# Order of work inside one step of the stick-breaking attention: logits, sigmoids and scan put ahead of the other units' work

## The chip, the cores and the metric

The kernel runs on one core of one Trainium2 chip. The metric is the device time of one execution in microseconds (us). Within a core the engines named here work in parallel, each through its own list of instructions: PE (TensorE, matrix products and transposes), ACT (ScalarE, functions and copies), DVE (VectorE, elementwise work and scans), POOL (GpSimd, here mostly issues DMAs) and SP (issues DMAs). They meet only at semaphores.

## What is computed

The program runs two transformer layers over 512 tokens of width 1024. The change lies in the attention of the first one, which has 16 heads of width 64:

```python
for blk in range(L // SB_BLOCK):            # 4 blocks of 128 queries
    logits = einsum('bqhd,bkhd->bhqk', q[blk], k[:kend]) * scale
    mask = ki < qi
    log_fail = where(mask, log_sigmoid(-logits), 0.0)
    between = cumsum(log_fail, reverse) - log_fail
    w = where(mask, exp(log_sigmoid(logits) + between), 0.0)
    out = einsum('bhqk,bkhd->bqhd', w, v[:kend])
```

So a weight is sigmoid(logit) times the product of sigmoid(-logit') over all keys between it and the query.

## The kernel before, in words

**Units.** One head times one block of 128 queries is a unit: 64 units, numbered u = 4·head + block. Unit u has keys in 1, 2, 3 or 4 blocks of 128 (u mod 4 = 0, 1, 2, 3), so it is 128, 256, 384 or 512 columns wide. All matrix work is done on numbers split into a rounded high part and a remainder (fp32r), so that two or three passes give nearly full precision.

**The way of one unit.** Logits on PE (two matmuls and a masking one of bf16, `cstb`) go to bank 4 or 5. ACT makes two sigmoids from them (L1863, L1864). DVE runs one multiply-add scan over them from the last key to the first (L2692), which gives a running sum whose steps are handled by differences of the values. PE transposes the result, one 128x128 block at a time (L1568), into bank 6 or 3. ACT copies it rounded (L1853, the high part), DVE subtracts (L2677, the remainder). After every second unit PE sums these with the values in `summed` (4 matmuls for the first two units of a head, 8 for the last two) into bank 7. After a head's second pair ACT copies half of the bank out (L1846) and DVE adds the other half (L2671).

**Steps.** The code spreads a unit over steps. In step u each engine does in its `stick(u)`: for unit u the logits, sigmoids and scan; for unit u - 2 the transposes, rounding and remainder (`SB_LAG` = 2); for unit u - 3, where that is odd, the sums. `stick` also carries small preparations for the next head: ACT rounds its keys and queries in three pieces (`stack`, L1826, L1828, L1830, in steps with u mod 4 = 0, 1, 2) and its values (`round_values`, L1840, u mod 4 = 3); DVE makes the remainders (L2652 in u mod 4 = 1, L2655 in u mod 4 = 3, L2697 after it), and in steps 4 to 7 takes differences of values (L2661).

**The order of the work.** It is written out: the list STEPS is walked by every engine, and in this stage one attention step alternates with one slice of a large product (`gemm`, 6 matmuls of 512 columns: the gates and the output projection of the other branch). Eight slices make one block of weights. With a block go, always at the same places of eight steps: two roundings of weights on ACT (L1657, after slices 0 and 2), two remainders on DVE (L2088, after slices 2 and 4), one sigmoid on ACT (L1681, after slice 3) and one product on DVE (L2146, after slice 7). So the pattern repeats every eight steps, that is every two heads. The last three steps have no unit of their own and lie in the next stage.

Inside a step the kernel before does the old units first. On PE: sums of u - 3, transposes of u - 2, logits of u, then the slice. On ACT: the copy out of bank 7, the rounding of u - 2, the sigmoids of u, `stack`. On DVE: the addition from bank 7, the remainder of u - 2, the remainder of `stack`, the scan of u.

The waits that matter: the sums of a pair wait for the remainders of both of its units (`s_wTlo`), the transposes of v for the scan of v and for the remainder of v - 2, the logits of u for the sigmoids of u - 2, the sigmoids of u for its logits and for the scan of u - 2, the scan of u for its sigmoids and for the transposes of u - 3.

Of the kernel before, what the change touches and what calls it, by code (L numbers as in the profile page):

```python
# [23 lines left out]
ALU = mybir.AluOpType  # L24
ACT = mybir.ActivationFunctionType
# [6 lines left out]
P = 128  # L32
T = 512
D = 1024
NT = T // P
# [11 lines left out]
SH = 16  # L47
# [14 lines left out]
SB_LAG = 2  # L62
# [609 lines left out]
BANKS_TURNED = (6, 3)  # L672
# [60 lines left out]
def emit(nc, dram, spill, sums, wide_sums, out):  # L733
    ctx = ExitStack()
    with ctx:
# [43 lines left out]
        bank = [ctx.enter_context(nc.psum_tensor(f"bank{i}", [P, 512], F32)) for i in range(8)]  # L779

        ident = cst[:, CST.at("ident")]
# [54 lines left out]
        sb_w = mem(56, [3, T])  # L836
        sb_wT_hi = mem(64, [NT, 2 * P], rounded_arena)
# [3 lines left out]
        def sb_wT_lo(h):  # L841
            return mem(24 if h < SH // 2 else 72, [NT, 2 * P], rounded_arena)
# [237 lines left out]
        def value_head(u):  # L1080

            if u == 0:
                return 0
            return u // NT + 1 if u % NT == NT - 1 and u // NT + 1 < SH else None
# [111 lines left out]
        def _(pe):  # L1196
            def mm(o, lhsT, rhs, start, stop, **kw):
                return nc.tensor.matmul(o, lhsT, rhs, start=start, stop=stop, **kw)  # L1198
# [357 lines left out]
                                .then_inc(s_aux, 1)  # L1556

            def stick(u):
                v = u - SB_LAG - 1
                if 0 <= v < SH * NT and v % 2:  # L1560
                    summed(*divmod(v, NT))
                v = u - SB_LAG
                if 0 <= v < SH * NT:
                    pe.wait_ge(s_scan, v + 1)
                    if v >= 2:
                        pe.wait_ge(s_wTlo, v - 1)
                    for kb in range(v % NT + 1):
                        last = nc.tensor.transpose(bank[BANKS_TURNED[v % 2]][:, P * kb:P * kb + P], sb_w[:, v % 3, P * kb:P * kb + P], ident)  # L1568
                    last.then_inc(s_tr, 1)
                if u < SH * NT:  # L1570
                    h, qt = divmod(u, NT)
                    kend = P * (qt + 1)
                    if u >= 2:
                        pe.wait_ge(s_sig, u - 1)
                    if qt == 0:
                        pe.wait_ge(s_khi, 3 * (h + 1))
                        pe.wait_ge(s_klo, 2 * (h + 1))
                    ps = bank[BANK_LOGITS + u % 2]
                    if u == 0:
                        need_split(max(SPLITS.index(x) for x in SPLITS if x[:2] == ("turn", "y")) + 1)  # L1580
                    queries = q_hilo[:, h % 2, P * qt:P * qt + P]
                    mm(ps[:, 0:kend], queries, k_hihi(h)[:, 0:kend], True, False)
                    mm(ps[:, 0:kend], queries, k_lo[:, h % 2, 0:kend], False, False)
                    mm(ps[:, kend - P:kend], identb, strict, False, True).then_inc(s_qk, 1)

            def summed(h, qt):

                pe.wait_ge(s_wT, NT * h + qt + 1)
                pe.wait_ge(s_wTlo, NT * h + qt + 1)
                if qt == 1:  # L1590
                    pe.wait_ge(s_vlo, h + 1)
                    if h == 1:
                        pe.wait_ge(*end_sem("v"))
                    if h >= 1:
                        pe.wait_ge(s_o, h)
                out_ = bank[BANK_STICK]
                passes = [(kb, half) for half in (sb_wT_hi, sb_wT_lo(h)) for kb in range(qt + 1)]
                passes.append(passes.pop(qt + 1))
                for n, (kb, half) in enumerate(passes):
                    first = P if kb == qt else 0  # L1600
                    last = mm(out_[:, P * (qt - 1) + first:P * qt + P], values_of(h)[:, kb, :], half[:, kb, first:2 * P],
                              n == 0, n == len(passes) - 1)
                last.then_inc(s_pv, 1)
# [35 lines left out]
        def _(act):  # L1639
# [180 lines left out]
            def stack(h, i):  # L1820
                own, other = head_rows(h)
                if h >= 2 and i == 0:
                    act.wait_ge(s_qk, NT * (h - 1))
                    act.wait_ge(s_klo, 2 * (h - 1))
                if i == 0:
                    A(k_hihi(h)[own, :], kf[own, h // 2, :], ACT.Copy).then_inc(s_khi, 1)  # L1826
                if i == 1:
                    A(k_hihi(h)[other, :], kf[own, h // 2, :], ACT.Copy).then_inc(s_khi, 1)  # L1828
                if i == 2:
                    A(q_hilo[own, h % 2, :], qf[own, h // 2, :], ACT.Copy).then_inc(s_khi, 1)  # L1830
# [11 lines left out]
            def stick(u):  # L1842
                h = summed_head(u)
                if h is not None:
                    act.wait_ge(s_pv, 2 * h + 2)
                    A(qf[HD * (h % 2):HD * (h % 2) + HD, h // 2, :], bank[BANK_STICK][HD:P, :], ACT.Copy).then_inc(s_orest, 1)  # L1846
                v = u - SB_LAG
                if 0 <= v < SH * NT:
                    kend = P * (v % NT + 1)
                    act.wait_ge(s_tr, v + 1)  # L1850
                    if v >= 2 and v % 2 == 0:
                        act.wait_ge(s_pv, v // 2)
                    A(sb_wT_hi[:, 0:v % NT + 1, P * (v % 2):P * (v % 2) + P],  # L1853
                      bank[BANKS_TURNED[v % 2]][:, 0:kend].rearrange("p (a b) -> p a b", b=P), ACT.Copy).then_inc(s_wT, 1)
                if u < SH * NT:
                    kend = P * (u % NT + 1)
                    act.wait_ge(s_qk, u + 1)
                    if u >= 2:
                        act.wait_ge(s_scan, u - 1)
                    if u == 0:  # L1860
                        act.wait_ge(s_dv, 1)
                    ps = bank[BANK_LOGITS + u % 2]
                    A(sb_sig[:, u % 2, 0:kend], ps[:, 0:kend], ACT.Sigmoid, scale=SCALE)  # L1863
                    A(sb_fail[:, u % 2, 0:kend], ps[:, 0:kend], ACT.Sigmoid, scale=-SCALE).then_inc(s_sig, 1)  # L1864
                    if u % NT < 3 and u // NT + 1 < SH:
                        stack(u // NT + 1, u % NT)
                if value_head(u) is not None:
                    round_values(value_head(u))

# [196 lines left out]
        def _(dve):  # L2066
# [598 lines left out]
            def stick(u):  # L2665
                h = summed_head(u)
                if h is not None:
                    rows_ = slice(HD * (h % 2), HD * (h % 2) + HD)
                    sums = bank[BANK_STICK]
                    dve.wait_ge(s_orest, h + 1)  # L2670
                    v.tensor_tensor(qf[rows_, h // 2, :], sums[0:HD, :], qf[rows_, h // 2, :], ALU.add).then_inc(s_o, 1)  # L2671
                o = u - SB_LAG
                if 0 <= o < SH * NT:
                    cols = slice(P * (o % 2), P * (o % 2) + P)
                    n = o % NT + 1
                    dve.wait_ge(s_wT, o + 1)
                    v.tensor_tensor(sb_wT_lo(o // NT)[:, 0:n, cols], bank[BANKS_TURNED[o % 2]][:, 0:P * n].rearrange("p (a b) -> p a b", b=P),  # L2677
                                    f32(sb_wT_hi[:, 0:n, cols]), ALU.subtract).then_inc(s_wTlo, 1)
                if NT <= u < 2 * NT:
                    steps_of_values(1, u - NT)  # L2680
                if u < SH * NT:
                    kend = P * (u % NT + 1)
                    if u % NT in (1, 3) and u // NT + 1 < SH:
                        stack(u // NT + 1, u % NT // 2)
                    if u == 0:
                        v.memset(zerob[:, :], 0.0).then_inc(s_zero, 1)
                    dve.wait_ge(s_sig, u + 1)
                    if u >= 3:
                        dve.wait_ge(s_tr, u - 2)
                    w = sb_w[:, u % 3, 0:kend]  # L2690
                    fail, sig = sb_fail[:, u % 2, 0:kend], sb_sig[:, u % 2, 0:kend]
                    v.tensor_tensor_scan(w[:, ::-1], fail[:, ::-1], sig[:, ::-1], 0.0, ALU.mult, ALU.add)\  # L2692
                        .then_inc(s_scan, 1)
                h = value_head(u)
                if h is not None:
                    dve.wait_ge(s_vhi, h + 1)
                    v.tensor_tensor(values_of(h)[:, :, HD:P], vt[:, :, HD * h:HD * h + HD], f32(values_of(h)[:, :, 0:HD]),  # L2697
                                    ALU.subtract).then_inc(s_vlo, 1)
# [275 lines left out]
```

## Time and profile before

| what | us |
|---|---|
| median of 3 runs | 1345.43 |
| the three runs | 1337.17, 1345.43, 1345.51 |
| the profiled execution, its own time | 1339.36 |
| its span in the trace | 1337.5 |
| PE busy in the span | 1315.6 (98%) |
| DVE busy | 896.6 (67%) |
| ACT busy | 685.1 (51%) |
| the attention stage, first to last scan (starts) | 303.6 to 463.4 |

The profiled execution is 6 us below the median of the runs. Matmuls are pipelined and their ends are modelled in the trace, so the distance from the start of one to the start of the next tells more than the busy time: a matmul that had to wait starts late. In the timeline each row has the start, the busy time, the engine, the line, what is written and read, and in brackets the idle time ahead of it and what ended that.

### The profile page before, as it was taken

Reading aid. Unit: us, or ns where it says so; the run is one execution under the profiler, and the core shown is the slowest. Engines: PE = TensorE matmul, PEld = TensorE weight load, DVE = VectorE, ACT = ScalarE, POOL = GpSimd, SP = SyncE. Lnnn points to the kernel's source line nnn. Section 1 sums busy time; section 2 is a strip of 40 time slices with the busy share of each in tenths; the row PEclk is TensorE's granted clock in tenths of the full one; section 3 lists DMA queues with packets and bytes.
Section 4 is the critical chain, followed back from the end, with each engine's and each line's share of the span. In section 5 each row is a group of like instructions: output and inputs, shape, how many; then the busy total and the mean of one; then the engine's idle time right before and its main releaser. Section 6 shows DMA issues by size and latency. Waiting matters only on the chain. (4 is left out here: it accounts for less than half of the span.)

```text
span 1337.5 us, 19852 instructions
## 1 busy us (share of the span) xinstructions
PE 1315.6 (98%) x7533; PEld 1117.4 (84%) x7533; DVE 896.6 (67%) x1433; ACT 685.1 (51%) x1263; POOL 141.5 (11%) x166
## 2 busy tenths in 40 slices
PE   9999999999999999999999999999999999999998
PEld 7888888887777788888788877888779998999896
DVE  5786654458888744443648977657558877787777
ACT  6454442458788643233526356664245654554453
POOL 0025310000000001110010021121110110000000
PEclk9999999999999999999999999999999999999999
DMA  5223113334554369882161278788995998555554
GB/s 171 79 79 95 63 64 105 100 110 148 121 129 98 106 221 239 215 215 95 63 207 54 80 173 173 173 158 162 278 240 168 298 261 265 189 189 185 183 167 168
DMA packets 60448, 210.20 MB, mean 157 GB/s; under 512 B 6724, under 2 KB 8132, under 8 KB 60098
## 3 DMA queue, kind: packets, MB, share of 16 engines
q1 hardware_dynamic: 41602, 142.86, 32.1%
q0 software_dynamic: 18176, 65.02, 23.1%
q10 hardware_dynamic: 576, 1.05, 0.3%
q8 instruction: 61, 1.00, 0.3%
q14 instruction: 33, 0.27, 0.1%
HBM read 201.57 MB, written 69.21 MB: 202 GB/s over the span
## 5 line engine op out<-in xcount | busy, mean ns | idle before, releaser
L1657 ACT ACTIVATE whi<-wraw 128x1024 fp32r<-128x1024 f32 (+1 forms) x184 | 190.8, 1049 | 204.5 <-PE bank L1198 97.0
L1198 PE MATMUL bank<-a_hi,whi 128*128 128x512 f32 (+1 forms) x800 | 290.4, 363 | 1.0 <-DVE arena L2274 0.5
L2088 DVE TENSOR_TENSOR wlo<-wraw,whi 128x1024 fp32r<-128x1024 f32 (+1 forms) x184 | 223.3, 1223 | 101.4 <-ACT whi L1657 97.8
L1198 PE MATMUL bank<-a_hi,wlo 128*128 128x512 f32 (+1 forms) x800 | 280.2, 350 | 0.0
L1198 PE MATMUL bank<-a_lo,whi 128*128 128x512 f32 (+1 forms) x800 | 279.3, 349 | 0.0
L1198 PEld LDWEIGHTS bank<-a_hi,whi 128*128 128x128 f32 x800 | 151.9, 190 | 20.0 <-issue 2.9
L1198 PEld LDWEIGHTS bank<-a_hi,wlo 128*128 128x128 f32 x800 | 151.3, 189 | 20.6
L1198 PEld LDWEIGHTS bank<-a_lo,whi 128*128 128x128 f32 x800 | 151.7, 190 | 18.7 <-issue 1.7
L1198 PE MATMUL bank<-arena 128*128 128x128 f32 (+6 forms) x1012 | 139.5, 288 | 2.8 <-DVE arena L2701 1.1
L1198 PEld LDWEIGHTS bank<-arena 128*128 128x128 f32 (+1 forms) x1012 | 123.8, 190 | 12.6 <-issue 5.3
L1198 PE MATMUL bank<-whi,a_hi 128*128 128x512 f32 x288 | 114.9, 399 | 1.4 <-DVE wlo L2088 0.7
L1198 PE MATMUL bank<-rounded_arena,whi 128*128 128x256 f32 x640 | 114.3, 281 | 0.4 <-ACT plain_a L1775 0.4
L1198 PE MATMUL bank<-whi,a_lo 128*128 128x512 f32 x288 | 112.4, 390 | 0.0
L1198 PE MATMUL bank<-wlo,a_hi 128*128 128x512 f32 x288 | 112.2, 390 | 0.0
L1198 PEld LDWEIGHTS bank<-rounded_arena,whi 128*128 128x128 f32 x640 | 98.1, 188 | 0.8 <-ACT whi L1657 0.5
L1198 PE MATMUL bank<-rounded_arena,wlo 128*128 128x256 f32 x320 | 89.8, 281 | 0.0
L1657 ACT ACTIVATE whi<-arena 128x1024 fp32r<-128x1024 f32 (+1 forms) x58 | 58.3, 1027 | 60.8 <-PE bank L1198 52.9
L2088 DVE TENSOR_TENSOR wlo<-arena,whi 128x1024 fp32r<-128x1024 f32 (+1 forms) x58 | 67.4, 1184 | 12.5 <-ACT whi L1657 12.5
L1198 PEld LDWEIGHTS bank<-whi,a_hi 128*128 128x128 f32 x288 | 54.1, 188 | 13.5 <-issue 1.6
L1198 PE MATMUL bank<-whi,b_hi 128*128 128x512 f32 x152 | 60.3, 397 | 4.3 <-DVE wlo L2088 4.2
L1198 PE MATMUL bank<-rounded_arena 128*128 128x256 f32 (+3 forms) x320 | 62.4, 315 | 2.0 <-DVE rounded_arena L2677 0.5
L1198 PEld LDWEIGHTS bank<-whi,a_lo 128*128 128x128 f32 x288 | 54.0, 188 | 11.4
(303 smaller groups left out, 2318.4 us busy)
## 6 DMA issues: line engine op xcount, KB each, us to landing
wraw<-in_wblk SPq DMA_DIRECT2D x128, 512.0 KB, 4.4
wide_sums<-in_wides POOLq DMA_DIRECT2D x60, 512.0 KB, 8.1
sums<-in_quarters POOLq DMA_DIRECT2D x30, 512.0 KB, 7.7
arena<-wide_sums SPq DMA_DIRECT2D x21, 512.0 KB, 4.6
wide_sums<-wide_sums POOLq DMA_DIRECT2D x20, 512.0 KB, 6.2
wraw<-wide_sums SPq DMA_DIRECT2D x19, 512.0 KB, 5.1
wraw<-in_wides SPq DMA_DIRECT2D x17, 512.0 KB, 5.1
arena<-in_wides SPq DMA_DIRECT2D x13, 512.0 KB, 5.5
```

The source lines that it names most:

```text
L1198: return nc.tensor.matmul(o, lhsT, rhs, start=start, stop=stop, **kw)
L1657: A(whi[n % 2][:, cols], tile, ACT.Copy).then_inc(s_hi, 1)
L2088: v.tensor_tensor(wlo[n % 2][:, cols], raw_of(n, i)[0], f32(whi[n % 2][:, cols]), ALU.subtract).then_inc(s_lo, 1)
```

## The change

In all three `stick` functions (PE, ACT, DVE) the part for unit u is moved ahead of the parts for the older units. No instruction is added, taken away or changed, and no wait either. Two pieces stay at the very front of their engines' steps, ahead of the moved part: ACT's copy out of bank 7 and DVE's addition from it.

```diff
@@ PE, stick(u)
-                v = u - SB_LAG - 1
-                if 0 <= v < SH * NT and v % 2:
-                    summed(*divmod(v, NT))
-                v = u - SB_LAG
-                if 0 <= v < SH * NT:
-                    pe.wait_ge(s_scan, v + 1)
...
                 if u < SH * NT:
                     h, qt = divmod(u, NT)
...
                     mm(ps[:, kend - P:kend], identb, strict, False, True).then_inc(s_qk, 1)
+                v = u - SB_LAG - 1
+                if 0 <= v < SH * NT and v % 2:
+                    summed(*divmod(v, NT))
+                v = u - SB_LAG
+                if 0 <= v < SH * NT:
+                    pe.wait_ge(s_scan, v + 1)
+                    if v >= 2:
+                        pe.wait_ge(s_wTlo, v - 1)
+                    for kb in range(v % NT + 1):
+                        last = nc.tensor.transpose(bank[BANKS_TURNED[v % 2]][:, P * kb:P * kb + P], sb_w[:, v % 3, P * kb:P * kb + P], ident)
+                    last.then_inc(s_tr, 1)
@@ ACT, stick(u): from ahead of the sigmoids and stack to behind them
+                v = u - SB_LAG
+                if 0 <= v < SH * NT:
+                    kend = P * (v % NT + 1)
+                    act.wait_ge(s_tr, v + 1)
+                    if v >= 2 and v % 2 == 0:
+                        act.wait_ge(s_pv, v // 2)
+                    A(sb_wT_hi[:, 0:v % NT + 1, P * (v % 2):P * (v % 2) + P],
+                      bank[BANKS_TURNED[v % 2]][:, 0:kend].rearrange("p (a b) -> p a b", b=P), ACT.Copy).then_inc(s_wT, 1)
@@ DVE, stick(u): from ahead of stack and the scan to behind them
+                o = u - SB_LAG
+                if 0 <= o < SH * NT:
+                    cols = slice(P * (o % 2), P * (o % 2) + P)
+                    n = o % NT + 1
+                    dve.wait_ge(s_wT, o + 1)
+                    v.tensor_tensor(sb_wT_lo(o // NT)[:, 0:n, cols], bank[BANKS_TURNED[o % 2]][:, 0:P * n].rearrange("p (a b) -> p a b", b=P),
+                                    f32(sb_wT_hi[:, 0:n, cols]), ALU.subtract).then_inc(s_wTlo, 1)
```

In the order below, `rounded_arena<-bank` are the roundings and remainders of transposed units, `arena<-arena` of DVE the scans, and the widths tell the unit. DVE in two steps with u mod 8 = 2 and 3, from the addition of bank 7 to the values, before:

```order
L2671 TENSOR_TENSOR arena<-bank,arena 64x512 [waits s_sb_out_rest]
L2677 TENSOR_TENSOR rounded_arena<-bank,rounded_arena 128x128 [waits s_sb_wT]
L2692 SCALAR_TENSOR_TENSOR arena<-arena 128x384 [waits s_sb_turned,s_sb_sigmoids]
L2088 TENSOR_TENSOR wlo<-wraw,whi 128x1024 [waits s_weights_hi]
L2677 TENSOR_TENSOR rounded_arena<-bank,rounded_arena 128x2x128 [waits s_sb_wT]
L2655 TENSOR_TENSOR rounded_arena<-arena,rounded_arena 64x512 [waits s_stacks_rounded]
L2692 SCALAR_TENSOR_TENSOR arena<-arena 128x512 [waits s_sb_turned,s_sb_sigmoids]
L2697 TENSOR_TENSOR rounded_arena<-arena,rounded_arena 128x4x64 [waits s_values_rounded]
```

and DVE at the same place now:

```order
L2671 TENSOR_TENSOR arena<-bank,arena 64x512 [waits s_sb_out_rest]
L2685 SCALAR_TENSOR_TENSOR arena<-arena 128x384 [waits s_sb_turned,s_sb_sigmoids]
L2692 TENSOR_TENSOR rounded_arena<-bank,rounded_arena 128x128 [waits s_sb_wT]
L2088 TENSOR_TENSOR wlo<-wraw,whi 128x1024 [waits s_weights_hi]
L2655 TENSOR_TENSOR rounded_arena<-arena,rounded_arena 64x512 [waits s_stacks_rounded]
L2685 SCALAR_TENSOR_TENSOR arena<-arena 128x512 [waits s_sb_turned,s_sb_sigmoids]
L2692 TENSOR_TENSOR rounded_arena<-bank,rounded_arena 128x2x128 [waits s_sb_wT]
L2697 TENSOR_TENSOR rounded_arena<-arena,rounded_arena 128x4x64 [waits s_values_rounded]
```

The remainder of two blocks (128x2x128), which the next sums need, has moved from ahead of `stack` and the scan of 512 columns to behind both.

ACT from the sigmoids of the step before to the copy out of bank 7 (u mod 4 = 1, then 2), before:

```order
L1853 ACTIVATE rounded_arena<-bank 128x4x128 [waits s_sb_turned]
L1863 ACTIVATE arena<-bank 128x256 [waits s_sb_sums,s_logits]
L1864 ACTIVATE arena<-bank 128x256
L1828 ACTIVATE rounded_arena<-arena 64x512
L1846 ACTIVATE arena<-bank 64x512 [waits s_sb_summed]
```

and ACT there now:

```order
L1855 ACTIVATE arena<-bank 128x256 [waits s_sb_sums,s_logits]
L1856 ACTIVATE arena<-bank 128x256
L1828 ACTIVATE rounded_arena<-arena 64x512
L1865 ACTIVATE rounded_arena<-bank 128x4x128 [waits s_sb_turned]
L1846 ACTIVATE arena<-bank 64x512 [waits s_sb_summed]
```

The rounding of four blocks has moved behind two sigmoids, which wait for this step's logits, and behind a piece of `stack`.

## Rows read from the trace of the kernel before

**Rows 1.** Windows: two heads; us, busy of PE, PEld, DVE, ACT, POOL, PEclk, DMA share.
```profile
340.90:361.30 20.40, 20.22 (x118) 16.14 (x117) 17.29 (x28) 16.56 (x38) 1.64 (x2) 1.00 0.62 141
```

**Rows 2.** Waits by total, times and longest: DVE in 300:470, PE over all.
```profile
DVE rounded_arena L2677 <- ACT rounded_arena L1853: 10.5, 9, 1.4
...
PE bank L1198 <- DVE wlo L2088: 4.9, 6, 1.5
```

**Rows 3.** Timeline of PE: sums (x4, x8 of 128x256), logits, masks (cstb), slices, transposes.
```profile
341.28 0.62 PE L1198 MATMUL bank<-rounded_arena 128*128 128x256 f32 x4
...
346.19 1.17 PE L1198 MATMUL bank<-rounded_arena 128*128 128x256 f32 x8
...
351.62 0.70 PE L1198 MATMUL bank<-rounded_arena 128*128 128x256 f32 x4
...
352.41 0.42 PE L1198 MATMUL bank<-rounded_arena 128*128 128x128 f32 x2
...
352.71 0.48 PE L1198 MATMUL bank<-b_hi,whi 128*128 128x512 f32 x1
...
354.19 0.60 PE L1568 MATMUL bank<-cst,arena 128*128 128x128 f32 x4
354.54 0.48 PE L1198 MATMUL bank<-rounded_arena 128*128 128x256 f32 x2
354.86 0.23 PE L1198 MATMUL bank<-cstb 128*128 128x128 bf16 x1
...
356.47 1.18 PE L1198 MATMUL bank<-rounded_arena 128*128 128x256 f32 x8
...
361.64 0.62 PE L1198 MATMUL bank<-rounded_arena 128*128 128x256 f32 x4
```

**Rows 4.** Timeline of ACT, the same two heads.
```profile
344.73 0.58 ACT L1853 ACTIVATE rounded_arena<-bank 128x512 fp32r<-128x512 f32 x1
...
355.31 0.38 ACT L1863 ACTIVATE arena<-bank 128x256 f32<-128x256 f32 x1
...
355.99 0.63 ACT L1828 ACTIVATE rounded_arena<-arena 64x512 fp32r<-64x512 f32 x1
357.68 0.59 ACT L1846 ACTIVATE arena<-bank 64x512 f32<-64x512 f32 x1 [1.06 <-PE bank L1198]
...
358.85 0.50 ACT L1864 ACTIVATE arena<-bank 128x384 f32<-128x384 f32 x1
359.22 0.62 ACT L1830 ACTIVATE rounded_arena<-arena 64x512 fp32r<-64x512 f32 x1
359.88 0.39 ACT L1853 ACTIVATE rounded_arena<-bank 128x256 fp32r<-128x256 f32 x1
```

**Rows 5.** Timeline of DVE, the same two heads.
```profile
345.35 0.69 DVE L2677 TENSOR_TENSOR rounded_arena<-bank,rounded_arena 128x512 fp32r<-128x512 f32 x1 [1.24 <-ACT rounded_arena L1853]
...
348.02 0.68 DVE L2671 TENSOR_TENSOR arena<-bank,arena 64x512 f32<-64x512 f32 x1 [0.54 <-ACT arena L1846]
348.73 0.29 DVE L2677 TENSOR_TENSOR rounded_arena<-bank,rounded_arena 128x128 fp32r<-128x128 f32 x1
349.09 0.96 DVE L2692 TENSOR_TENSOR_SCAN arena<-arena 128x384 f32<-128x384 f32 x1
...
351.10 0.42 DVE L2677 TENSOR_TENSOR rounded_arena<-bank,rounded_arena 128x256 fp32r<-128x256 f32 x1
351.55 0.69 DVE L2655 TENSOR_TENSOR rounded_arena<-arena,rounded_arena 64x512 fp32r<-64x512 f32 x1
352.27 1.22 DVE L2692 TENSOR_TENSOR_SCAN arena<-arena 128x512 f32<-128x512 f32 x1
353.41 0.40 DVE L2697 TENSOR_TENSOR rounded_arena<-arena,rounded_arena 128x256 fp32r<-128x256 f32 x1
...
358.31 0.68 DVE L2671 TENSOR_TENSOR arena<-bank,arena 64x512 f32<-64x512 f32 x1 [0.79 <-ACT arena L1846]
...
360.29 0.42 DVE L2677 TENSOR_TENSOR rounded_arena<-bank,rounded_arena 128x256 fp32r<-128x256 f32 x1
```

More of the change, by code:

```diff
@@ L1558, in stick @@
             def stick(u):
-                v = u - SB_LAG - 1
-                if 0 <= v < SH * NT and v % 2:
-                    summed(*divmod(v, NT))
-                v = u - SB_LAG
-                if 0 <= v < SH * NT:
-                    pe.wait_ge(s_scan, v + 1)
[L1565 to L1569, printed above, removed]
                 if u < SH * NT:
@@ L1846, in stick @@
                     A(qf[HD * (h % 2):HD * (h % 2) + HD, h // 2, :], bank[BANK_STICK][HD:P, :], ACT.Copy).then_inc(s_orest, 1)
[L1847 to L1854, printed above, removed]
                 if u < SH * NT:
@@ L2671, in stick @@
                     v.tensor_tensor(qf[rows_, h // 2, :], sums[0:HD, :], qf[rows_, h // 2, :], ALU.add).then_inc(s_o, 1)
[L2672 to L2678, printed above, removed]
                 if NT <= u < 2 * NT:
```

## The prediction, made before the changed kernel ran

> **What bounds the kernel now.** I read the windows first. In two heads of the attention stage PE shows 20.22 of 20.40 us busy, DVE 17.29 and ACT 16.56, at a granted clock of 1.00 [rows 1]. PE leads, and the other two have about 3 and 4 us free in every 20. Then the timeline of PE, by starts, since its busy time hides short waits. The eight-step pattern is cut by its sums: a short one (4 matmuls) at 341.28, a long one (8) at 346.19, short at 351.62, long at 356.47, short at 361.64 [rows 3]. I call the head from 341.28 to 351.62 A (it carries the rounding and remainder of a piece of weights between its two last steps), the one from 351.62 to 361.64 B. The intervals are 4.91 and 5.43 us in A, 4.85 and 5.17 in B; together 20.36.
>
> Who sets these starts is seen in the timelines of ACT and DVE. In A the long sums start at 346.19, right behind DVE's remainder of four blocks (345.35 plus 0.69) and that 0.62 behind its rounding at 344.73 [rows 4, 5]; the short ones at 351.62 right behind the remainder that ends at 351.52 [rows 5]. In B the short sums at 361.64 have 0.93 us to spare over the remainder that ends at 360.71 [rows 5]. So PE is nearly full, but twice or so in two heads the chain transposes, rounding, remainder, sums already ends last, by a few tenths. No wait of PE comes from the logits, sigmoids or scan: a scan's result is wanted only two steps later. DVE in turn waits for ACT's rounding, 10.5 us in 9 waits [rows 2].
>
> **The change, part by part.** It moves and neither adds nor removes. On each engine it puts in front what has over a step of slack (logits, sigmoids, scan) and puts behind it what the next sums wait for.
>
> **Long sums to short sums, A.** Now: the copy out of bank 7 and its addition on DVE at 348.02 cannot start before the long sums end, and from there DVE has no gap up to the remainder of two blocks that ends at 351.52. After the change the piece of `stack` (351.55 to 352.27, 0.72 us) and the scan of 512 columns (352.27 to 353.41, 1.14 us) [rows 5] stand ahead of that remainder: 1.86 us more in a chain that already ends last. Besides, the scan of 384 columns comes directly behind the addition and must wait for its sigmoids. After the copy's start these take 0.62 (357.68 to its end, plus a start), 0.37 for the first sigmoid (358.85 to 359.22 is such a step) and 0.50 for the second [rows 4]; with 0.04 to start, the scan begins 1.53 after the copy, in A at 348.92, where the addition would allow 348.73: 0.19 more. Interval: 5.43 + 1.86 + 0.19 = 7.48, which is 2.05 more. ACT's rounding of weights stands ahead of the sigmoids of 512 columns; copy, sigmoids, `stack`, rounding and that piece together put their end some 5.4 us behind the start of the long sums, and the scan wants them at about 5.8: not late, but by 0.4 only.
>
> **Long to short, B.** No weights here. The copy starts at 357.68, the scan of 384 can begin at 359.21; with it (0.91), the short remainder (0.30), `stack` (0.72), the scan of 512 (1.14) and the remainder of two blocks (0.42) that ends at 362.70. The sums start 0.10 later, 6.33 behind the long ones, against 5.17: the 0.93 to spare is used up and 1.16 us is added.
>
> **Short sums to long sums.** The rounding of four blocks now stands behind the sigmoids of 256 columns, and these wait for this step's logits. From the short sums to that step's mask matmul it is 3.24 (351.62 to 354.86); without the logits of 128 (352.41 to 352.71, 0.30, now ahead of the sums) and the four transposes (354.19 to 354.54, 0.35, now behind) 2.59, and the mask matmul takes 0.23 [rows 3]: sigmoids at 2.85. Two sigmoids take 0.68 (355.31 to 355.99), `stack` 0.66 (359.22 to 359.88) [rows 4]; the rounding starts at 4.19, the remainder 0.62 later, the sums 0.84 after that (344.73 to 345.35 to 346.19): 5.65. PE itself would be there at about 4.9. That is 0.74 more than the 4.91 of A and 0.80 more than the 4.85 of B.
>
> **The sum.** Between the 16 long sums and the short ones behind them lie 15 intervals, 7 of A and 8 of B: 7 x 2.05 = 14.4, 7 x 1.16 = 8.1, and the last, where no next head has to be stacked, 1.16 - 0.72 = 0.4. From short to long, 15 that have logits in them: 7 x 0.74 = 5.2, 7 x 0.80 = 5.6, the last 0.80 - 0.66 = 0.1. In the first two heads' overlap DVE also takes four differences of values, ahead of scans, and two of them stand in the chain; taken like the row of 0.68 [rows 5], 1.4. Sum 35.2, say 35 us. On the profiled execution's own 1339.4 that makes 1374; on the median of the runs, 1345.4, it makes 1380. Two of the three runs lie at the upper value, so I take 1379.
>
> **What costs nothing.** DMAs are issued by SP and POOL against counts of products and weights; they only get more time. The logits of 128 at a head's start wait for `stack`'s remainder on DVE, which in A now ends near 5.8 behind the long sums where PE would come at 4.6; the short sums wait until 7.48 anyway, and the logits' 0.3 fits in between. The slices wait for nothing new.
>
> The unknown is how exactly the durations hold when neighbours change. Ends: in the chain of A the added pieces are whole instructions on an engine without a gap, so at least 1.86 stays there; in the other three intervals the PE side is the floor and the gain cannot exceed what is lost now, some 0.25 us at each of the two late sums of A and 0.1 in B. From below, 28 (all idle stretches used a little better, 0.2 in each of 30 intervals); from above, 45, when ACT's sigmoids come late in A by half a piece of weights and each of the other intervals by 0.2.
>
> The windows show DVE at 85% and ACT at 81% of two heads against PE at 99% [rows 1]. The Trainium skill (Perfetto Trace Analysis, Identifying the Most-Contended Engine) takes occupancy as a fair measure for the vector and scalar engines and says to work on the one that is most contended. Read by shares alone it would put no price on this move, and the sum would be near 0; by the chain it is 35. The free 3 us of DVE lie, by its rows, in waits for ACT, so they can't be spent where the chain needs them; I go by the chain.
>
> **Rivals.**
> (1) Nothing to tell from no change. Idle time in DVE and ACT takes the move. Even a gain is thinkable by one mechanism: in A the rounding of four blocks sits behind a rounding of weights, and if the earlier sigmoids let ACT reach both sooner, the 0.25 + 0.27 + 0.1 us that the sums wait in two heads disappear, 8 x 0.6 = 5 us, 1340. It decides where the remainder ends ahead of PE's arrival, 4.9 behind the short sums. Against it: the sigmoids in front of it cannot begin before 2.85, and 2.8 us of chain follow.
> (2) Only one of the two chains bites. Only short to long: 11 us, 1356; only long to short: 23 us, 1368. For it: three of the four intervals rest on small margins. Against: in A the added 1.86 us has no gap to go to.
> (3) It goes deeper: ACT's sigmoids of 512 come late in A, and the rounding of weights (about 1 us) enters the chain: 7 us more, 1387 and up to 1393.
> (4) The granted clock falls in the new waits. PE's longest wait so far is 1.5 us [rows 2], the new ones are about 2.5 in A, and the trace has 1.00 in the stage [rows 1]. If the array ran at its lower level, 1.2 GHz, through the stage, PE's 9.8 us or so for a head would be 19.6 against the chain's 12.6: some 16 x 7 = 110 us more, about 1490. Against it: in the same stretch PE still works some 80% of the time. The Trainium skill (TensorE: Matmul & The Clock Gate, HAM oscillation) has the clock fall back to half after idle gaps of PE and gives this as what costs real kernels; the trace of before has no gap in the stage that would test it.
> That the change does not do what it says is excluded by the order of instructions, which shows the moves on the three engines.
>
> **How the numbers follow.** The forecast, 1379, with 1365 to 1391 around it: 0.79. Rival 1: 0.05. Rival 2: 0.08, about half of it within 1%. Rival 3 beyond 1391: 0.05. Rival 4: 0.03. About 1% (13 us) is what a measurement of this kernel can tell from no change. Faster by more than that 0.02, within it 0.06, slower 0.92. The range reaches a little into rivals 2 and 3: 1362 to 1393.
>
> **What would show it.** In the changed kernel's windows two heads take about 25.1 us (7.48 + 6.33 + 2 x 5.65) in place of 20.4. In PE's timeline the long sums start about 5.65 behind the short ones, the short ones 7.5 (A) and 6.3 (B) behind the long ones, and DVE's remainder ends a tenth ahead of each. The waits name DVE's remainder as what ends PE's idle time, some 2.5 and 1.5 us long. Outside the stage nothing moves. I am wrong if two heads stay under 21.5 us, if the waits of PE name the scan or the sigmoids, or if the granted clock is below 1.00 in the stage.

## The result and the profile after

The changed kernel takes 1381.90 us (median of 4 runs, 1374.54 to 1386.72) against 1344.38 us (4 runs, 1337.17 to 1345.51) for the kernel before: ratio 1.0298, 95% interval 1.0265 to 1.0332. It is slower by some 37 us. Its profiled execution is the longest of the four, 1386.72 us with a span of 1384.9.

In the timeline of PE for two heads, with the sums as landmarks (answers to [rows 3]):

```profile
364.06 0.41 PE L1198 MATMUL bank<-rounded_arena 128*128 128x128 f32 x2 [1.16 <-DVE rounded_arena L2655]
364.31 0.23 PE L1198 MATMUL bank<-cstb 128*128 128x128 bf16 x1
365.58 0.70 PE L1198 MATMUL bank<-rounded_arena 128*128 128x256 f32 x4 [1.05 <-issue]
...
370.32 0.23 PE L1198 MATMUL bank<-cstb 128*128 128x128 bf16 x1
371.14 1.18 PE L1198 MATMUL bank<-rounded_arena 128*128 128x256 f32 x8 [0.60 <-DVE rounded_arena L2692]
...
377.41 0.70 PE L1198 MATMUL bank<-rounded_arena 128*128 128x256 f32 x4 [1.05 <-issue]
...
382.82 1.18 PE L1198 MATMUL bank<-rounded_arena 128*128 128x256 f32 x8 [0.45 <-DVE rounded_arena L2692]
```

The intervals between long and short sums are to be read from the starts: 365.58 to 371.14 is 5.56, on to 377.41 is 6.27, on to 382.82 is 5.41. The interval ahead of 365.58, from the long sums at 358.08, is 7.50. Every one of them now has a wait of PE in it. The wait of A is in two pieces with a head's first logits between them: 1.16 us that end with `stack`'s remainder (L2655), then 1.05 until the sums may start. "issue" names nobody, but DVE's rows show who:

```profile
359.92 0.69 DVE L2671 TENSOR_TENSOR arena<-bank,arena 64x512 f32<-64x512 f32 x1 [1.99 <-ACT arena L1846]
360.81 0.96 DVE L2685 TENSOR_TENSOR_SCAN arena<-arena 128x384 f32<-128x384 f32 x1 [0.21 <-ACT arena L1856]
361.77 0.29 DVE L2692 TENSOR_TENSOR rounded_arena<-bank,rounded_arena 128x128 fp32r<-128x128 f32 x1
361.98 1.22 DVE L2088 TENSOR_TENSOR wlo<-wraw,whi 128x1024 fp32r<-128x1024 f32 x1
363.22 0.69 DVE L2655 TENSOR_TENSOR rounded_arena<-arena,rounded_arena 64x512 fp32r<-64x512 f32 x1
363.94 1.23 DVE L2685 TENSOR_TENSOR_SCAN arena<-arena 128x512 f32<-128x512 f32 x1
365.08 0.40 DVE L2692 TENSOR_TENSOR rounded_arena<-bank,rounded_arena 128x256 fp32r<-128x256 f32 x1
```

From the addition to the last remainder DVE does one thing after the other, with a single gap of 0.21 us ahead of the first scan, which waits for its sigmoids; that remainder ends at 365.48 and the sums start at 365.58. Before, the remainder stood ahead of L2655 and the scan [rows 5].

Between short and long sums the chain goes through ACT (rows of the other head, A):

```profile
380.16 0.38 ACT L1855 ACTIVATE arena<-bank 128x256 f32<-128x256 f32 x1
...
380.85 0.63 ACT L1828 ACTIVATE rounded_arena<-arena 64x512 fp32r<-64x512 f32 x1
381.38 0.57 ACT L1865 ACTIVATE rounded_arena<-bank 128x512 fp32r<-128x512 f32 x1
```

The rounding waits its turn behind two sigmoids and a piece of `stack`, 1.22 us in all (1.34 in B); in the old order it came ahead of them.

The second thing is the granted clock. In windows of the changed kernel (us, busy of PE, PEld, DVE, ACT, POOL, PEclk, DMA share, GB/s):

```profile
340.81:365.58 24.77, 20.48 (x116) 16.45 (x117) 17.48 (x28) 16.82 (x38) 2.46 (x3) 1.00 0.51 107
...
392.00:394.00 2.00, 2.00 (x6) 1.52 (x6) 1.88 (x3) 0.09 (x1) 0.00 (x0) 0.50 0.93 322
```

The first line is two heads, from one A to the next. In the second the clock is 0.50, the lower of the two levels, 1.2 GHz, and only 6 matmuls start in 2 us. Such stretches come five times in the stage: around 313 and 327, behind the first two short sums, and around 392, 443 and 494, behind short sums that end an A. Each follows a wait for `stack`'s remainder (0.74 and 0.81 us at the first two, 1.16 in A) and one of 1.05. At 392 the interval from short to long sums is 7.14 (390.33 to 397.47) where the clean one is 5.56: 1.6 us.

The last long sums start at 509.14, before at 469.13: the stage is 40.0 us longer. The other 7.4 of the 47.4 by which the spans differ come later, between 1010 and 1030 us, where a weight arrived late (ACT's rounding waited 5.33 us for its DMA), PE waited 3.9 us once and the clock fell behind that wait, to 0.66 on average from 1025 to 1030 (the waits: PE bank L1198 <- DVE wlo L2088: 6.6, 5, 3.9, before 4.9, 6, 1.5 [rows 2]). That part of the program is the same in all kernels below, and from the last long sums to the end of the span their profiled executions took 867.1 to 876.8 us; the kernel before lies at 868.4, the changed one at 875.8. So I put the 7.4 down to the two executions and not to the change; that the change has no part in it is argued from this spread and not tested.

### The profile page after: what moved, and what is told of

Its sections match the earlier page's. It is cut to its first block and busy times, and to the rows that moved or that the text cites. A ratio compares the mean times of both kernels' runs of the same rounds, so it can differ in the third digit from the quotient of the medians.

```text
span 1384.9 us, 19852 instructions
## 1 busy us (share of the span) xinstructions
PE 1325.9 (96%) x7533; PEld 1127.1 (81%) x7533; DVE 898.0 (65%) x1433; ACT 687.0 (50%) x1263; POOL 141.0 (10%) x166
## 3 DMA queue, kind: packets, MB, share of 16 engines
q10 hardware_dynamic: 576, 1.05, 0.3%
## 5 line engine op out<-in xcount | busy, mean ns | idle before, releaser
L1198 PE MATMUL bank<-a_hi,whi 128*128 128x512 f32 (+1 forms) x800 | 290.9, 364 | 1.2 <-DVE arena L2274 0.5
L2088 DVE TENSOR_TENSOR wlo<-wraw,whi 128x1024 fp32r<-128x1024 f32 (+1 forms) x184 | 223.3, 1224 | 97.4 <-ACT whi L1657 93.8
L1198 PE MATMUL bank<-a_hi,wlo 128*128 128x512 f32 (+1 forms) x800 | 280.4, 350 | 0.0
L1198 PE MATMUL bank<-a_lo,whi 128*128 128x512 f32 (+1 forms) x800 | 279.5, 349 | 0.0
L1198 PEld LDWEIGHTS bank<-a_hi,whi 128*128 128x128 f32 x800 | 151.8, 190 | 20.6 <-issue 3.6
L1198 PEld LDWEIGHTS bank<-a_hi,wlo 128*128 128x128 f32 x800 | 151.4, 189 | 20.6
L1198 PEld LDWEIGHTS bank<-a_lo,whi 128*128 128x128 f32 x800 | 152.0, 190 | 18.7 <-issue 1.7
L1198 PE MATMUL bank<-arena 128*128 128x128 f32 (+6 forms) x1012 | 139.1, 287 | 2.9 <-DVE arena L2349 1.5
L1198 PEld LDWEIGHTS bank<-arena 128*128 128x128 f32 (+1 forms) x1012 | 123.5, 189 | 12.7 <-issue 5.3
L1198 PE MATMUL bank<-rounded_arena,whi 128*128 128x256 f32 x640 | 114.3, 281 | 3.1 <-ACT plain_a L1775 3.1
L1198 PE MATMUL bank<-whi,a_hi 128*128 128x512 f32 x288 | 114.9, 399 | 1.7 <-DVE wlo L2088 0.9
L1198 PE MATMUL bank<-whi,a_lo 128*128 128x512 f32 x288 | 112.4, 390 | 0.0
L1198 PE MATMUL bank<-wlo,a_hi 128*128 128x512 f32 x288 | 112.2, 390 | 0.0
L1198 PEld LDWEIGHTS bank<-rounded_arena,whi 128*128 128x128 f32 x640 | 98.1, 188 | 3.4 <-issue 1.9
L1198 PE MATMUL bank<-rounded_arena 128*128 128x256 f32 (+3 forms) x320 | 62.1, 309 | 32.8 <-issue 14.7
L1198 PE MATMUL bank<-rounded_arena,wlo 128*128 128x256 f32 x320 | 89.9, 281 | 0.0
L1198 PEld LDWEIGHTS bank<-rounded_arena 128*128 128x128 f32 x320 | 48.8, 193 | 46.5 <-issue 28.0
L2088 DVE TENSOR_TENSOR wlo<-arena,whi 128x1024 fp32r<-128x1024 f32 (+1 forms) x58 | 67.5, 1184 | 15.8 <-ACT whi L1657 15.8
L1198 PE MATMUL bank<-whi,b_hi 128*128 128x512 f32 x152 | 60.8, 400 | 7.4 <-DVE wlo L2088 5.6
L1198 PEld LDWEIGHTS bank<-whi,a_hi 128*128 128x128 f32 x288 | 54.1, 188 | 13.6 <-issue 1.8
```

The source lines that it names most:

```text
L2088: v.tensor_tensor(wlo[n % 2][:, cols], raw_of(n, i)[0], f32(whi[n % 2][:, cols]), ALU.subtract).then_inc(s_lo, 1)
```

## The experiments

My theory at the start: the price is in two chains from one set of sums to the next, one through DVE (scan and `stack` ahead of the remainder) and one through ACT (sigmoids and `stack` ahead of the rounding). The rivals: PE's own order; parts that add up; and, new with the result, how much of it is the clock. For every kernel the intervals are read from the starts of the sums in its timeline. s-l is short to long, l-s long to short; the repeated values where the clock is at its full level (in dve_only that value of B s-l, 5.86, stands only once: behind the other six A the clock fell). The ratios are to the kernel before as it ran beside each, 1341.3 to 1342.7 us, and 1344.4 beside the changed one:

| kernel | A s-l | A l-s | B s-l | B l-s | two heads | time, us | ratio to before, 95% interval |
|---|---|---|---|---|---|---|---|
| before | 4.91 | 5.43 | 4.85 | 5.17 | 20.36 | | 1 |
| changed | 5.41 | 7.50 | 5.56 | 6.27 | 24.74 | 1381.9 | 1.0298 (1.0265 to 1.0332) |
| pe_only | 5.00 | 6.50 | 4.79 | 5.46 | 21.75 | 1353.6 | 1.0089 (1.0071 to 1.0108) |
| act_only | 6.57 | 6.56 | 6.31 | 5.87 | 25.31 | 1382.1 | 1.0300 (1.0249 to 1.0351) |
| dve_only | 6.12 | 7.58 | 5.86 | 6.70 | 26.26 | 1399.8 | 1.0422 (1.0380 to 1.0464) |
| act_dve | 6.58 | 7.52 | 6.30 | 6.71 | 27.11 | 1394.8 | 1.0409 (1.0372 to 1.0445) |
| scan512_last | 5.41 | 6.55 | 5.56 | 5.16 | 22.68 | 1360.2 | 1.0150 (1.0126 to 1.0175) |
| after_rest_1_5 | 5.42 | 6.37 | 5.56 | 6.26 | 23.61 | 1367.2 | 1.0201 (1.0182 to 1.0220) |
| pe_mixed | 5.00 | 5.44 | 5.07 | 4.65 | 20.16 | 1341.8 | 0.9990 (0.9970 to 1.0010) |
| mixed_rest_3_5 | 5.00 | 5.44 | 5.07 | 4.66 | 20.17 | 1341.8 | 1.0014 (0.9994 to 1.0035) |
| after_filled | 5.41 | 7.50 | 5.56 | 6.27 | 24.74 | 1376.7 | 1.0261 (1.0232 to 1.0290) |
| mixed_round_0_5 | 5.05 | 4.66 | 5.00 | 4.66 | 19.37 | 1337.5 | 0.9963 (0.9945 to 0.9982) |

**The three parts apart.** Each engine's `stick` is taken from the old or the changed kernel. The edits are given in short, as the order of the parts (- old, + new; a line without a sign is as before).

pe_only: PE's from the changed kernel, ACT's and DVE's old.

```diff
 PE    stick(u): -sums, transposes, logits   +logits, sums, transposes
 ACT   stick(u):  copy out, rounding, sigmoids, stack
 DVE   stick(u):  addition, remainder, stack, scan
```

> Only PE's order is changed: logits, then sums, then transposes; ACT and DVE work in their old order. Chain theory (the price lies in the rounding and the remainder standing behind the new unit's work on ACT and DVE): PE's order costs nothing by itself, since the chain behind the transposes and behind the long sums is the old one. Short to long sums 4.8 to 4.95 us (before 4.85 to 4.91), long to short 5.4 in A, 5.0 in B. Time within 4 us of before. Rival (the sums and transposes lose their place on PE): this kernel carries most of the 37 us.

Measured 1353.6, 12 us over before: my theory missed here, the rival did not hit either. Where the time went is plain in PE's timeline, at the end of A:

```profile
354.04 0.41 PE L1198 MATMUL bank<-rounded_arena 128*128 128x128 f32 x2 [1.39 <-DVE rounded_arena L2655]
354.29 0.23 PE L1198 MATMUL bank<-cstb 128*128 128x128 bf16 x1
354.33 0.71 PE L1198 MATMUL bank<-rounded_arena 128*128 128x256 f32 x4
```

A head's first logits wait for `stack`'s remainder. In the old order they stood behind the sums and the transposes, now they hold up both, and the sums follow them at once: they had been free to go, since DVE's remainder for them had ended at 353.17. This gives A 6.50 for 5.43. In the whole stage PE waits 13.9 us, in 15 waits, for that remainder of `stack`, and the clock does not fall.

act_only: ACT's from the changed kernel.

```diff
 ACT   stick(u): -copy out, rounding, sigmoids, stack   +copy out, sigmoids, stack, rounding
```

> Only ACT's order is changed: sigmoids and stack ahead of the rounding of the older unit. Chain theory: in the old order of PE the logits of 256 end 3.47 us behind the short sums; two sigmoids (0.68), stack (0.66), rounding (0.62) and remainder with its start of the sums (0.84) make short to long 6.3 in place of 4.9, 15 times 1.4 = 21 us; long to short in A 6.4 in place of 5.4 (7 us), B hardly longer. Sum about 28 us slower, with some clock loss on top: 1370 to 1382. Rival (PE's place carries it): near 0. Rival (the parts add up): less than 37 together with the DVE part.

1382.1. Short to long 6.31 in B (expected 6.3) and 6.57 in A, long to short 6.56 in A (6.4). B's long to short is 5.87 for 5.17, where I had it "hardly longer". ACT's rows say why:

```profile
373.19 0.60 ACT L1855 ACTIVATE arena<-bank 128x512 f32<-128x512 f32 x1 [0.57 <-PE bank L1198]
...
374.16 0.39 ACT L1865 ACTIVATE rounded_arena<-bank 128x256 fp32r<-128x256 f32 x1
```

The sigmoids of 512 columns wait 0.57 us for their logits, which in PE's old order stand behind the sums and transposes, and the rounding now stands behind these sigmoids. This part alone is as slow as the whole change.

dve_only: DVE's from the changed kernel.

```diff
 DVE   stick(u): -addition, remainder, stack, scan   +addition, stack, scan, remainder
```

> Only DVE's order is changed: stack's remainder and the scan ahead of the remainder of the older unit, while ACT still rounds the older unit before it makes the sigmoids. Chain theory: the remainder now waits for sigmoids that come behind the rounding. Short to long about 6.1 in A and 5.85 in B (16 us in all), long to short 7.65 in A and 6.5 in B (26 us): 42 us slower and some clock loss, 1387 to 1397, so more than the whole change. Rival (the parts add up to 37): well under 37.

1399.8, 18 us slower than the whole change and 3 above the range I gave. Intervals 6.12, 7.58, 5.86, 6.70 against 6.1, 7.65, 5.85, 6.5. The clock fell behind six of the seven A, and once more in the first head, more often than in any other kernel here (its mean is 0.988 in the profiled execution). DVE's rows show the crossing of two orders:

```profile
370.45 0.68 DVE L2652 TENSOR_TENSOR rounded_arena<-arena,rounded_arena 64x512 fp32r<-64x512 f32 x1
371.94 0.69 DVE L2685 TENSOR_TENSOR_SCAN arena<-arena 128x256 f32<-128x256 f32 x1 [0.82 <-ACT arena L1864]
372.55 0.67 DVE L2692 TENSOR_TENSOR rounded_arena<-bank,rounded_arena 128x512 fp32r<-128x512 f32 x1
```

The remainder, whose rounding is done, waits behind a scan, and the scan for a sigmoid that ACT makes after that rounding.

act_dve: both, with PE's old.

> ACT's and DVE's order changed, PE's as before. Chain theory: long to short as in the changed kernel (7.5 and 6.3), short to long 6.3 in place of its 5.5, because the logits of 256 now stand behind four transposes and the ones ahead of them: about 10 us more than the whole change, 1390 to 1400. That is, the PE part of the change gives back some 10 us. Rival (PE's place costs): faster than the whole change.

1394.8, 13 us more than the whole change where I expected about 10: with DVE and ACT in the new order, PE's part gives time back, since the logits of 256 columns, on which ACT's chain starts, no longer stand behind four transposes and a head's first logits. The intervals say more than that: short to long 6.58 and 6.30 as expected, but B's long to short is 6.71, where I had the 6.3 of the changed kernel. Here too the sigmoids of 512 columns wait 0.57 us for their logits, and the scan then 0.47 us for the sigmoids. By the intervals the difference would be 18 us; the clock fell less often (twice in the stage, in the changed kernel five times). The parts do not add up at all: 12, 41 and 58 us over before for one engine each (the medians less 1341.3), 37 for the three.

**What in the DVE chain.** scan512_last: the changed kernel, DVE's remainder moved ahead of the scan only where the unit is 512 wide.

```diff
                     if u % NT in (1, 3) and u // NT + 1 < SH:
                         stack(u // NT + 1, u % NT // 2)
+                    if u % NT == 3:
+                        rest_of_turned(u)
...
-                o = u - SB_LAG
...
+                if u % NT < 3 or u >= SH * NT:
+                    rest_of_turned(u)
```

(`rest_of_turned` holds the lines of the remainder.)

> The changed kernel, but in steps with u mod 4 = 3 DVE does the older unit's remainder between stack and the scan of 512 columns, so only that scan (1.14 us) leaves the chain from long to short sums. Chain theory: long to short 6.35 in A (7.50 now) and about 5.3 in B (6.27 now), short to long unchanged (5.57, 5.43): 8.1 + 7 = 15 us less than the changed kernel, and fewer falls of the clock since PE's waits get shorter: 1358 to 1366. Rival (ACT's order sets the long waits, DVE's is hidden): no gain beyond 3 us.

1360.2. A l-s 6.55 for 7.50, B 5.16 for 6.27, the others as they were. A falls 0.2 short of the 6.35 expected: the remainder now waits 0.19 us for ACT's rounding. One scan's place is worth 7 x 0.95 + 7 x 1.11 = 14 us of the 22 gained against the changed kernel (1381.8 where it was run again); no fall of the clock is left in the stage, which goes with the rest.

after_rest_1_5: the changed kernel with the weights' work out of A's long to short.

```diff
     for m in range(1, len(blocks)):
+        if blocks[m - 1]["w"] == "gate_ssd" and blocks[m]["w"] == "gate_ssd":
+            triggers[m] = [(m - 1, 0), (m - 1, 5)], [(m - 1, 1), (m - 1, 5)]
         triggers.setdefault(m, ([(m - 1, 0), (m - 1, 2)], [(m - 1, 2), (m - 1, 4)]))
```

> The changed kernel, but in the attention stage the weights' remainders on DVE come after slices 1 and 5 (instead of 2 and 4) and the second rounding on ACT after slice 5: no weight work stands between long and short sums in A any more. Chain theory: A becomes like B, 6.3 in place of 7.5; the other intervals stay; 7 x 1.2 = 8 us less than the changed kernel, and if the falls of the granted clock come from A's long waits they go as well: 1366 to 1373, granted clock near 1.00 in the stage. Rival (clock falls from any wait in the stage): the clock still falls as often and the gain is 8 at most.

1367.2, and A l-s 6.37. In six of the seven A it gives 1.13, together 7 us of the 15. The clock fell in two places only: behind the first head's long to short (7.16; the differences of values, L2661, stand in it) and behind the last A (7.51), two intervals that the edit does not shorten. In the two traces the last long sums start 11.8 us earlier than in the changed kernel run again: besides the 7, two falls of the clock fewer are some 3 us, and the first short sums come 1.7 earlier.

**The clock by itself.** after_filled: spare matmuls in PE's waits, after_again: the changed kernel beside it.

```diff
                         pe.wait_ge(s_khi, 3 * (h + 1))
+                        if u > 4 and u % 8 == 4:
+                            for _ in range(4):
+                                mm(bank[BANK_LOGITS][:, :], k_hihi(h)[:, 0:P], k_hihi(h)[:, :], True, True)
                         pe.wait_ge(s_klo, 2 * (h + 1))
...
                     mm(ps[:, kend - P:kend], identb, strict, False, True).then_inc(s_qk, 1)
+                    if u > 4 and qt == 0:
+                        pe.wait_ge(s_sig, u)
+                        for _ in range(3):
+                            mm(bank[BANK_LOGITS + 1][:, :], k_hihi(h)[:, 0:P], k_hihi(h)[:, :], True, True)
```

> The changed kernel with spare matmuls of 512 columns put into PE's long waits: four ahead of a head's first logits in A, three behind them in A and B; their results are overwritten or never read. If part of the 37 us is the granted clock that falls after those waits (5 falls of 1.3 to 1.9 us each in the profiled run of the changed kernel): the intervals stay 7.5, 6.3, 5.6, 5.4, the falls go, and the time is 5 to 9 us under the changed kernel run beside it, 1372 to 1376. If the falls have another cause they stay, and the time is the same or longer.

> The changed kernel once more, beside after_filled on the same chip: 1375 to 1387, granted clock mean 0.992 to 0.995.

1376.7 against 1381.8 for the changed kernel beside it (medians of 4; the two don't overlap: 1375.5 to 1377.8, 1380.9 to 1386.1). That is 5.1 us less, at the low end of the 5 to 9 that I expected. The chain's intervals are the same to 0.01, and no 2 us of the stage show a clock below 0.99. The windows over the whole stage, after_again and after_filled:

```profile
303.00:515.00 212.00, 179.13 (x970) 144.05 (x969) 144.80 (x222) 137.30 (x298) 12.76 (x19) 0.97 0.39 103
```

```profile
303.00:515.00 212.00, 196.18 (x1066) 155.24 (x1065) 146.54 (x225) 139.97 (x302) 12.76 (x19) 1.00 0.41 112
```

(The second window reaches further into the program than the first, as the stage ends earlier; the spare matmuls are 7 x 4 and 14 x 3.) With 70 more matmuls the stage is shorter: the last long sums start at 501.53, in after_again at 507.75, before at 469.13. So 32.4 us are the chains at full clock and 6.2 the clock, in these executions.

**What the 12 us of PE's part were, and a faster version.** pe_mixed: the old kernel, PE's logits ahead of sums and transposes (`older`) except for a head's first unit.

```diff
             def stick(u):
+                if u % NT and u < SH * NT:
+                    logits(u)
+                older(u)
+                if u % NT == 0 and u < SH * NT:
+                    logits(u)
```

> The kernel before, with PE's logits ahead of sums and transposes except in steps with u mod 4 = 0, where they stay behind. It tells what the 12 us of the PE part alone are. If they are the logits of a head's first unit, which wait for stack's remainder on DVE and now hold up the short sums: this kernel is back at the time of before, within 3 us. If they are the place of the sums behind logits in general: still 8 us or more slower.

1341.8, ratio 0.9990: with only a head's first logits put back behind the sums, the 12 us are gone. B's intervals sum to 9.72 in place of 10.02, A's are 10.44 for 10.34.

mixed_rest_3_5: pe_mixed, and the weights' remainders after slices 3 and 5 in this stage.

```diff
+            triggers[m] = [(m - 1, 0), (m - 1, 2)], [(m - 1, 3), (m - 1, 5)]
```

> The kernel before, with PE's order of pe_mixed and the weights' remainders on DVE after slices 3 and 5 (rounding after 0 and 2 as before). By the chains all three small waits of PE in two heads (0.25, 0.27, 0.1 us in the old kernel) go: two heads take 19.6 to 19.8 in place of 20.36, 4 to 6 us faster than before, ratio 0.995 to 0.997. Rival: the weights' remainder at slice 5 delays the addition from bank 7 and gives it back, no difference.

No difference that can be told (0.9994 to 1.0035), and not by the rival I had named. A l-s stays 5.44, with this line in its waits of PE, and DVE's remainder of two blocks names the same:

```profile
PE bank L1200 <- ACT rounded_arena L1863: 4.3, 7, 0.6
...
351.61 0.42 DVE L2687 TENSOR_TENSOR rounded_arena<-bank,rounded_arena 128x256 fp32r<-128x256 f32 x1 [1.05 <-ACT rounded_arena L1863]
```

It is ACT's rounding of two blocks, which stands behind ACT's rounding of weights. Both engines' weight work had bound this wait: in the old kernel ACT's rounding ended at 351.06, and DVE, done with its weights, began the remainder at 351.10. Taking away one shows nothing.

mixed_round_0_5: the second rounding of weights after slice 5 too.

```diff
-            triggers[m] = [(m - 1, 0), (m - 1, 2)], [(m - 1, 3), (m - 1, 5)]
+            triggers[m] = [(m - 1, 0), (m - 1, 5)], [(m - 1, 3), (m - 1, 5)]
```

> mixed_rest_3_5 with the second rounding of weights on ACT after slice 5 too. In mixed_rest_3_5 the interval from long to short sums in A stayed 5.44, now with ACT's rounding as what ends the wait. If that rounding stands behind the weights' rounding only: A falls to about 4.7, two heads take 19.4 to 19.6 us in place of 20.36, 5 to 7 us less than before in the stage, ratio 0.995 to 0.997. Rival: another wait takes its place (ACT's copy out of bank 7 behind the moved rounding): no difference.

1337.5 against 1342.7 beside it, ratio 0.9963 (0.9945 to 0.9982): a little faster than both kernels. PE's long sums and one window of 20 us:

```profile
345.23 1.18 PE L1200 MATMUL bank<-rounded_arena 128*128 128x256 f32 x8
...
354.89 1.18 PE L1200 MATMUL bank<-rounded_arena 128*128 128x256 f32 x8
...
364.60 1.18 PE L1200 MATMUL bank<-rounded_arena 128*128 128x256 f32 x8
```

```profile
345.00:365.00 20.00, 20.00 (x123) 16.70 (x122) 17.90 (x28) 17.11 (x38) 1.64 (x2) 1.00 0.60 138
```

No row of PE has an idle stretch there; two heads take 19.37 us, and I take this for what PE's own work asks for. The old kernel had 1.0 us in two heads to lose (20.36), the changed one loses 5.4.

## Why the prediction was right, and which step was wrong

- **Forecast and range.** 1379 (1362 to 1393) against 1381.9; slower by over 1%, which had 0.92. That the two lie within 3 us is in part luck, as the bullets on the sum and the clock show.
- **Who bounds.** That PE is nearly full but is released by a chain, and that a scan has more than a step of slack, held: both parts that put the new unit's work ahead of rounding or remainder are slower, scan512_last puts one scan back behind the remainder and gains, no wait of PE in the stage names a scan or a sigmoid, and mixed_round_0_5 won back the 1.0 us.
- **Long to short.** A forecast 7.48, measured 7.50; B 6.33 and 6.27. The rows carried this: the added pieces were whole instructions on a DVE without a gap. scan512_last and after_rest_1_5 each took one of the pieces out and got about its length back, 0.95 to 1.13.
- **Short to long.** Forecast 5.65 for both heads, measured 5.41 and 5.56. This term was taken too large, 0.77 more than before on average where 0.60 was measured: the sigmoids start 2.75 behind the short sums, not 2.85, and `stack` costs ACT 0.53 to 0.65 for the 0.66 I took. In 15 intervals it is 2.5 us.
- **The sum.** 35 us for the chains; measured 32.4 at full clock (after_filled). The ends of the stage had terms of their own: the first short sums come 1.7 us later (311.96 for 310.25), which the sum left out, and the last long to short is 0.5 shorter than before (6.04 for 6.54) where it had 0.4 more. The lower end, "28", is a slip: 0.2 in 30 intervals taken from 35 leaves 29.
- **The clock.** As a rival it had 3 chances in 100 and a price of 110, for a stage that runs at the lower level throughout. It was neither all nor nothing: the clock fell behind some of the long waits, four or five times in an execution, for 6 to 8 us. The text says "I am wrong if [...] the granted clock is below 1.00 in the stage", and that happened: this step failed, and it is the largest cost that the sum had at nothing: 6.2 us in these executions. The time came out near the forecast all the same because the two errors, some 2.5 us too many in the chains and 6 too few for the clock, point opposite ways.
- **How the waits look.** I expected waits of 2.5 and 1.5 us that end with the remainder of the older unit. In A they are 1.16 and 1.05 with the first logits of a head in between, the first ended by `stack`'s remainder; in B one of 1.05, and 0.45 to 0.60 ahead of the long sums. That this second wait exists I had seen, and had called it free "since the logits' 0.3 fits in between". In the whole change it was. Alone, on PE, it costs 12 us, and my expectation for pe_only, which had left it out, was wrong.
- **By shares alone.** Shares of busy time would have had no price for the move. The trace does not bear that reading out: DVE's share is lower than before (17.48 of 24.77 us over two heads, 17.29 of 20.40 in [rows 1]) while it holds PE up more. The Trainium skill (Perfetto Trace Analysis, Identifying the Most-Contended Engine), which I had cited for that reading, says to use occupancy to find the bottleneck engine; PE has the highest in both traces, but who makes PE wait had to be read from the chain.

Open: why the clock falls behind some of the equal waits and not behind others. In both traces of the changed kernel they lie behind the same three of the seven waits of A, though all seven look alike: in the 2 us ahead of each PE is busy for 0.48 to 0.50 us and the DMA share is 0.55 to 0.66, with a fall behind it or without. Nor does the length of the wait decide: PE waits 2.22 us at the end of A in dve_only and 2.15 to 2.18 in act_dve, and the clock falls behind six of seven there and behind one of seven here. That mixed_round_0_5 needs both of its edits, PE's order as well as the moved weight work, was not tested either.

## What to carry to other kernels

Where engines walk the same list of steps, ask of every piece that is moved forward how much later its result is wanted, and of every piece behind it who waits for it: here a full step of slack was spent on what had it already, and paid for by what had 0.1 us or, in B, 0.93. Price such a move by laying the rows of the waiting engine in the new order from one landmark to the next; shares of busy time have no place for it. Do not expect the parts of such a change to add up, and when a wait does not go with its cause, look for a second one that ends within a few hundredths of the first.

## What the runs showed of the hardware

In the changed kernel two waits of PE of 1.16 and 1.05 us, with a head's first logits between them, were followed by a granted clock of 0.50 in three of seven cases, and each such fall cost 1.5 to 1.6 us on top of the wait. In pe_only single waits of 1.39 us brought no fall; in act_only falls stand behind two waits of 1.66 us; in dve_only one fall cost 2.7 us (8.52 for 5.86). The Trainium skill (TensorE: Matmul & The Clock Gate, HAM oscillation) describes the clock falling back to half after idle gaps; the traces agree, 0.50 behind these gaps, but not behind every one of them. Putting matmuls without use into the gaps, seven in A and three in B, removed all falls and 5 us of time (1381.8 to 1376.7): work that nobody needs made the kernel faster.
